# Layernorm scale and shift of a spatial-gating unit moved behind its position-mixing matmul

## The diff under test

V becomes only (v - mean) * rstd. Gamma, a per-partition column in the mixed layout, and RT = beta x rowsum(W) + bias are applied on the way out of PSUM, in a pass into a new fp32 buffer TMP; the product with U then reads TMP. RT is computed once a stage by small matmuls from the transposed weights. The transposes of the weights now stand behind the v projection. The bias matmul of each block and the broadcast loads of gamma and beta are gone; gamma comes with the parameter table.

```diff
-        DMA("sp", GLN, sgu_ln_g[j].partition_broadcast(128), [], [bGB])
-        DMA("sp", BLN, sgu_ln_b[j].partition_broadcast(128), [], [bGB])
+        DMA("sp", BROW[0:1, :], sgu_ln_b[j:j + 1, :], [], [bBROW])
         DMA("sp", BST[0:1, :, :], sgu_bs[j:j + 1, :, :], [], [bBST])
         DMA("sp", WSS, sgu_ws[j].rearrange("g p q -> p g q"), [], [bWSS])
-        bk, bb = next_bank()
-        for g in range(4):
-            TR(bk[:, g * 128:(g + 1) * 128], WSS[:, g, :], IDENT[:], [bWSS, bIDENT], [bb])
-        ACOPY(WST.rearrange("p g n -> p (g n)"), bk[:], [bb], [bWST])
...
             P.add("dve", (lambda o_, i_: (lambda e: e.bn_aggr(out=o_, in_=i_)))(MVT[:, t, :], STT6[:, t, :]), [bSMV], [bSMV])
+        bk, bb = next_bank()
+        for g in range(4):
+            TR(bk[:, g * 128:(g + 1) * 128], WSS[:, g, :], IDENT[:], [bWSS, bIDENT], [bb])
+        ACOPY(WST.rearrange("p g n -> p (g n)"), bk[:], [bb], [bWST])
+        bk, bb = next_bank()
+        for g in range(4):
+            MM(bk[0:1, g * 128:(g + 1) * 128], ONESB[:, 0:1], WST[:, g, :], True, True, [bONES, bWST], [bb])
+        ACOPY(RS[0:1, :, :].rearrange("p g n -> p (g n)"), bk[0:1, :], [bb], [bRS])
+        bk, bb = next_bank()
+        for g in range(4):
+            MM(bk[:, g * 128:(g + 1) * 128], BROW[0:1, g * 128:(g + 1) * 128], RS[0:1, g, :], True, False, [bBROW, bRS], [bb])
+            MM(bk[:, g * 128:(g + 1) * 128], ONES[0:1, :], BST[0:1, g, :], False, True, [bONES, bBST], [bb])
+        VCOPY(RT.rearrange("p g n -> p (g n)"), bk[:], [bb], [bRT])
         ACT(SDT, MVT[:, :, 1], AF.Sqrt, [bSMV], [bSMV], bias=EPS)
         P.add("dve", lambda e: e.reciprocal(out=SDT, in_=SDT), [bSMV], [bSMV])
         for t in range(NT):
-            vg = VG[:, t, :]
-            TS(vg, vg, MVT[:, t, 0:1], SDT[:, t:t + 1], ALU.subtract, ALU.mult, [bVG[t], bSMV], [bVG[t]])
-            TT(vg, vg, GLN, ALU.mult, [bVG[t], bGB], [bVG[t]])
-            TT(V[:, t, :], vg, BLN, ALU.add, [bVG[t], bGB], [bV[t]])
+            TS(V[:, t, :], VG[:, t, :], MVT[:, t, 0:1], SDT[:, t:t + 1], ALU.subtract, ALU.mult, [bVG[t], bSMV], [bV[t]])
...
             for b in range(NB):
                 bk, bb = next_bank()
-                MM(bk[:], ONES[0:1, :], BST[0:1, g, :].unsqueeze(1).broadcast_to([1, 4, 128]), True, False,
-                   [bONES, bBST], [bb])
                 for i in range(4):
                     t = 4 * b + i
-                    MM(bk[:, i * 128:(i + 1) * 128], V[:, t, gsl], WST[:, g, :], False, i == 3, [bV[t], bWST], [bb])
-                TT(YAB[:, 4 + g, blk(b)], bk[:], U[:, blk(b)], ALU.mult, [bb, bU], [bYAB[4 + g][b]])
+                    MM(bk[:, i * 128:(i + 1) * 128], V[:, t, gsl], WST[:, g, :], True, True, [bV[t], bWST], [bb])
+                ti = (g * NB + b) % 2
+                tmp = TMP[:, ti, :]
+                STT(tmp.rearrange("p (i n) -> p i n", i=4), bk[:].rearrange("p (i n) -> p i n", i=4), gcol,
+                    RT[:, g, :].unsqueeze(1).broadcast_to([128, 4, 128]), ALU.mult, ALU.add, [bb, bPT, bRT], [bTMP[ti]])
+                TT(YAB[:, 4 + g, blk(b)], tmp, U[:, blk(b)], ALU.mult, [bTMP[ti], bU], [bYAB[4 + g][b]])
```

More of the change, by code:

```diff
@@ L36 @@
 R_H0 = 424
+R_SGUG = 440
 NROWS = 512
@@ L774, in even_mixer @@
         SMV = bigf(o, 128); o += 128
-        GLN = bigf(o, 512); o += 512
-        BLN = bigf(o, 512); o += 512
+        BROW = bigf(o, 512); o += 512
+        RS = bigf(o, 512).rearrange("p (g n) -> p g n", g=4); o += 512
+        RT = bigf(o, 512).rearrange("p (g n) -> p g n", g=4); o += 512
+        TMP = bigf(o, 1024).rearrange("p (i n) -> p i n", i=2); o += 1024
         BST = bigf(o, 512).rearrange("p (g n) -> p g n", g=4); o += 512
@@ L779, in even_mixer @@
         WST = bigb(o, 256).rearrange("p (g n) -> p g n", g=4); o += 256
+        assert o <= 24576, o
         bV = [fenced("V%d" % t) for t in range(NT)]
-        bU = fenced("U"); bVG = [fenced("VG%d" % t) for t in range(NT)]; bSMV = fenced("SMV"); bGB = fenced("GLNBLN"); bBST = fenced("BST"); bWSS = fenced("WSS"); bWST = fenced("WST")
-        DMA("sp", GLN, sgu_ln_g[j].partition_broadcast(128), [], [bGB])
-        DMA("sp", BLN, sgu_ln_b[j].partition_broadcast(128), [], [bGB])
+        bU = fenced("U"); bVG = [fenced("VG%d" % t) for t in range(NT)]; bSMV = fenced("SMV"); bBROW = fenced("BROW"); bBST = fenced("BST"); bWSS = fenced("WSS"); bWST = fenced("WST")
+        bRS = fenced("RS"); bRT = fenced("RT"); bTMP = [fenced("TMP0"), fenced("TMP1")]
+        DMA("sp", BROW[0:1, :], sgu_ln_b[j:j + 1, :], [], [bBROW])
         DMA("sp", BST[0:1, :, :], sgu_bs[j:j + 1, :, :], [], [bBST])
         DMA("sp", WSS, sgu_ws[j].rearrange("g p q -> p g q"), [], [bWSS])
-        bk, bb = next_bank()
-        for g in range(4):
-            TR(bk[:, g * 128:(g + 1) * 128], WSS[:, g, :], IDENT[:], [bWSS, bIDENT], [bb])
-        ACOPY(WST.rearrange("p g n -> p (g n)"), bk[:], [bb], [bWST])
         STT6 = SMV[:, 0:72].rearrange("p (t k) -> p t k", t=NT)
@@ L807, in even_mixer @@
         for t in range(NT):
-            vg = VG[:, t, :]
-            TS(vg, vg, MVT[:, t, 0:1], SDT[:, t:t + 1], ALU.subtract, ALU.mult, [bVG[t], bSMV], [bVG[t]])
-            TT(vg, vg, GLN, ALU.mult, [bVG[t], bGB], [bVG[t]])
-            TT(V[:, t, :], vg, BLN, ALU.add, [bVG[t], bGB], [bV[t]])
+            TS(V[:, t, :], VG[:, t, :], MVT[:, t, 0:1], SDT[:, t:t + 1], ALU.subtract, ALU.mult, [bVG[t], bSMV], [bV[t]])
         for g in range(4):
             gsl = slice(g * 128, (g + 1) * 128)
+            gcol = PT[:, R_SGUG + j * 4 + g:R_SGUG + j * 4 + g + 1]
             for b in range(NB):
@@ L1095 @@
     base[R_LAM:R_LAM + 16] = np.asarray(lru_lam, f32).reshape(16, 128)
+    base[R_SGUG:R_SGUG + 8] = np.asarray(sgu_ln_g, f32).reshape(8, 128)
     in_maps = []
```

## The computation

```python
def layer_norm(x, g, b):
    ...
    return ((xf - mu) * lax.rsqrt(var + LN_EPS) * g + b).astype(x.dtype)

def sgu_mixer(u, v, g, b, ws, bs):
    B_, S = u.shape[:2]
    u = jax.nn.gelu(u)
    v = layer_norm(jax.nn.gelu(v), g, b)
    vc = v.reshape(B_, S // CHUNK, CHUNK, SGU_GROUPS, SGU_GROUP_DIM)
    mix = jnp.einsum('gpq,bcqgd->bcpgd', ws, vc) + bs.T[None, None, :, :, None]
    return u * mix.reshape(B_, S, D_SGU)
```

## Where the time went without the edit

| what | value |
|---|---|
| two runs | 2806.61 and 2840.51 us, median 2823.56 us |
| profiled execution, its own time | 2808.19 us |
| its span on the slowest core | 2806.6 us |
| busy: TensorE, VectorE, ScalarE | 82%, 43%, 29% |
| chain that ended last: PE, DVE, DMA | 69%, 14%, 6% |
| mean granted TensorE clock | 0.898 |
| granted clock, 1640 to 1670 us | 0.61 |
| PE busy, 1640 to 1670 us | 16.48 of 30 us |

### One profiled run, no edit

How to read it: one execution, slowest core, us unless ns; L and a number is a source line. 1 busy time by engine, 2 the same in 40 slices (tenths; PEclk the granted TensorE clock), 3 DMA queues, 4 the chain that set the end, 5 groups by cost and what they waited for, 6 DMA issues and landing times.

```text
span 2806.6 us, 30476 instructions; the slowest of 8 cores (2790.1 to 2806.6 us)
## 1 busy us (share of the span) xinstructions
PE 2288.4 (82%) x10874; PEld 1037.1 (37%) x11069; DVE 1215.8 (43%) x1533; ACT 810.3 (29%) x1215; POOL 149.1 (5%) x150
## 2 busy tenths in 40 slices
PE   4455887999958979999945479789998688899995
PEld 3122333444323434444312134344443233344443
DVE  2575364521252374421457654643113525552136
ACT  2573043320221152310228522523012213432011
POOL 1100000011000000010000000000100000000000
PEclk7677798999979989999967679899999899999997
DMA  9651224679141026578130203076764101136402
GB/s 185 91 77 27 30 30 60 91 97 100 15 78 61 1 31 91 91 91 90 21 44 0 41 1 57 4 120 91 91 60 60 49 30 30 30 46 61 46 1 91
DMA packets 252677, 162.19 MB, mean 58 GB/s; under 512 B 138258, under 2 KB 248946, under 8 KB 252532
## 3 DMA queue, kind: packets, MB, share of 16 engines
q0 software_dynamic: 235776, 134.75, 37.0%
q1 hardware_dynamic: 16756, 25.48, 2.8%
HBM read 288.63 MB, written 6.34 MB: 105 GB/s over the span
## 4 chain that ended last, share of the span: by engine, by line
PE 69%; DVE 14%; DMA 6%; issue 5%; ACT 5%; DVEq 0%; POOL 0%; SPq 0%; ACTq 0%; POOLq 0%
PE pb L303 69%; DVE XS L321 6%; DVE BIG L321 3%; DMA RING<-w_ada 2%; DMA RING<-ffn_w 2%; ACT BIG L309 2%; ACT HB L309 2%; DVE BIG L492 1%; DVE BIG L336 1%; DVE XS L327 1%; DVE BIG L327 1%; ACT BIG L312 1%; DMA BIG<-pd 1%; DVE BIG L318 0%; DVE BIG L714 0%
## 5 line engine op out<-in xcount | busy, mean ns | idle before, releaser
L303 PE MATMUL pb<-HB,RING 128*128 128x512 bf16 x3568 | 836.7, 394 | 72.3 <-DMA RING<-ffn_w 22.5
L303 PE MATMUL pb<-BIG,RING 128*128 128x512 bf16 x3763 | 831.4, 380 | 6.1 <-issue 1.3
L303 PEld LDWEIGHTS pb<-HB,RING 128*128 128x128 bf16 x3648 | 366.3, 101 | 530.6 <-issue 138.6
L303 PEld LDWEIGHTS pb<-BIG,RING 128*128 128x128 bf16 x3840 | 375.4, 98 | 452.5 <-issue 7.1
L336 DVE SCALAR_TENSOR_TENSOR BIG<-pb,BIG 128x512 bf16<-128x512 f32 (+1 forms) x400 | 273.5, 690 | 377.8 <-ACT BIG L309 354.3
L309 ACT ACTIVATE BIG<-pb 128x512 bf16<-128x512 f32 (+1 forms) x432 | 257.8, 597 | 568.5 <-PE pb L303 559.1
L336 DVE SCALAR_TENSOR_TENSOR XS<-pb,MOD,XS 128x512 f32<-128x512 f32 x192 | 142.3, 748 | 556.2 <-PE pb L303 546.1
L303 PE MATMUL pb<-BIG 128*128 128x512 bf16 (+1 forms) x817 | 193.4, 385 | 176.8 <-ACT BIG L312 113.2
L303 PE MATMUL pb<-XS,ONES 128*128 128x512 f32 x384 | 213.9, 640 | 0.3
L303 PEld LDWEIGHTS pb<-BIG 128*128 128x128 bf16 x832 | 80.7, 102 | 301.7 <-issue 226.6
L309 ACT ACTIVATE HB<-XS 128x512 bf16<-128x512 f32 x64 | 40.2, 628 | 516.6 <-PE pb L303 485.4
(11 more groups left out here) (86 smaller groups left out, 1124.0 us busy)
## 6 DMA issues: line engine op xcount, KB each, us to landing
RING<-ffn_w POOLq DMA_DIRECT2D x64, 1024.0 KB, 10.3
RING<-w_ada POOLq DMA_DIRECT2D x48, 1024.0 KB, 14.8
RING<-w_in_ab POOLq DMA_DIRECT2D x8, 1024.0 KB, 10.7
BIG<-pd SPq DMA_DIRECT2D x4, 2048.0 KB, 9.6
BIG<-xin SPq DMA_DIRECT2D x12, 512.0 KB, 17.1
yout<-BIG SPq DMA_DIRECT2D x12, 512.0 KB, 3.6
RING<-w_out_ab POOLq DMA_DIRECT2D x4, 1024.0 KB, 9.6
RING<-w_out_c POOLq DMA_DIRECT2D x4, 1024.0 KB, 10.3
```

What stands on the lines that cost most here:

```text
L303: P.add("pe", lambda e: e.matmul(out, lhsT=lhsT, rhs=rhs, start=start, stop=stop), reads, writes)
```

## On the chip

Run time went down by 4.0%.

The changed kernel took 2707.61 us (median of 11 runs, 2700.5 to 2989.55) against 2818.5 us (10 runs, 2806.2 to 3176.76) for the kernel before: ratio 0.9602, 95% interval 0.9564 to 0.964. The medians include runs in which a die ran at a lower clock; the ratio leaves them out. The profiled execution took 2701.86 us against 2808.19, 106.3 us less.

A forecast was written before the change was run, and what follows sets the result against it. It took TensorE's waits in both spatial-gating stages, for late-loaded weights and VectorE's rebuild of V, as the bound. Gains of 20, 13 and 12 us less 3 make 42 us a stage, 84 in two: 2807 to 2723 us, range 2704 to 2750.

The forecast's parts named there:

- 20 us earlier: Head of each stage: with the transposes moved, the v projection ends near 1611 instead of 1630.8, 20 us won.
- its five free banks: Start of the v projection: five free PSUM banks take it from about 1584 to about 1595; ScalarE can drain from 1599.
- win 13 us: From the v projection's end to the first group's last mix: about 16 us instead of 29 us, 13 us won.
- the sum of 16 us: First group after the v projection: serial chain about 8 us, then twelve normalisations with gaps about 7.5 us more.
- nine bias matmuls of 1.3 us: Other three groups of a stage: nine fp32 bias matmuls of about 1.3 us leave TensorE, 12 us won.
- 3 us for a lower clock: Loss taken off the stage's gains: short stalls keep the clock at its lower level, about 3 us.
- the doubled VectorE epilogue: Each group: VectorE passes of 0.69 us go from one to two, 4.2 us a group, hidden under 6.5 us of TensorE work.
- the way not to be faster: Fenced buffers, new chain and doubled epilogue give back all but the bias: about 2795 us; within 2% 0.08, slower 0.02.
- the shift reaches the end: After the stages: later stages are released by buffers, so the 84 us won in two stages should reach the end.
- 42 us a stage: Total per spatial-gating stage: 20, 13 and 12 us won, about 3 us lost; 84 us in two stages.

## Afterwards

### Why the prediction was right, and where it was too small

The main cause: each of the two spatial-gating stages lost 51.4 us (111.4 to 60.0, 110.6 to 59.2 us), because TensorE hardly waits in them any more and its work there is shorter. In the second stage it was idle for 39.2 us before and 6.9 us after; its busy time fell from 71.4 to 52.4 us, as the bias matmuls are gone and its granted clock averaged 0.88 in place of 0.73. The two stages are 102.8 of the 106.3 us between the profiled executions, 2808.19 and 2701.86 us. Three parts make it up. Each undone alone in the changed kernel lengthened the two stages: the transposes put back first by 24.0 us, V in three passes by 40.8, the bias matmuls put back by 43.4. The sum is 108.2, not 102.8, because the parts are not independent: what one gives depends on the others.

- The prediction said that the v projection, no longer behind transposes that wait for a load, would end 20 us earlier in a stage. It ended 18.6 us earlier in the second stage and 17.0 in the first; in the second the wait of 22.99 us before the transposes is gone, and 5.17 us for a free PSUM bank came in its place, which the prediction had counted in with its five free banks. The kernel before with this order alone took 2773.49 us, 34.7 us less: the order is a cost of its own. With the transposes put back first in the changed kernel only 24.0 us returned, for two reasons. The weights then land about 4 us sooner than in the kernel before, as the broadcast loads of gamma and beta no longer stand ahead of them, and the new chain of copies and row sums is shorter (by 3.6 us in the second stage, 1.2 in the first).
- It said that dropping the two VectorE passes per tile would win 13 us between the v projection and the last mix of the first group, net of the new chain. It won 15.3 in the second stage and 17.0 in the first, and with three passes put back the kernel took 2744.31 us; TensorE then waits 1.8 us for each of nine of twelve tiles. But the path was not quite the one in the sum, which put 7.5 us of normalisations behind 8 us of chain and left out the first u projection, which TensorE runs between the chain and the mixes. In the second stage of the changed kernel TensorE took 5.6 us for the chain (1557.54 to 1563.18) and 7.5 for that u projection, partly at the lower clock; the normalisations ran beside it and ended at 1569.85, 0.8 us before it. That the sum of 16 us came near the measured 13.8 is in part luck: the two paths happen to be nearly equal.
- It said that nine bias matmuls of 1.3 us would give 12 us in the last three groups, and took off 3 us for a lower clock. This term failed, by size and by the sign of its second half: it gave 17.5 us (35.0 to 17.5). The granted clock there was 0.79 before and 1.00 after. With one-row fp32 matmuls put back the stretch was 35.0 us again at 0.79, with full-row bf16 matmuls of nearly the same length in their place 27.2 us at 1.00. So about 10 us are their time (1.05 us each at the upper clock; the 1.3 us are a mean that has some at the lower clock in it) and 7 us the clock, nearly all of it in the u projections behind them. The rows of before showed it: TensorE busy 34.80 of 34.90 us at a clock of 0.79.
- It said that the doubled VectorE epilogue hides under TensorE. It does: VectorE works 12.42 of 17.50 us there, and no matmul of those groups waits. So the way not to be faster that it named, in which the single U buffer lets the epilogue pace every group, did not come about. Its price of 2795 us takes off 12 us for the bias matmuls of one stage only; with both stages it would have been 2783 us.
- It said that the shift reaches the end, as later stages are released by buffers: 106.3 us at the end against 102.8 in the stages.

So 42 us a stage were forecast, 2723 us in all, and 51.4 came: the difference is the 8.5 us of the last groups, and small differences of opposite sign in the other two parts. The measured 2707.61 us lies inside the range of 2704 to 2750 us, but only 3.6 us above its lower end.

### What to carry to other kernels

An instruction that waits for a late load holds up all that stands behind it in its engine's queue: put work that is ready ahead of it (34.7 us here for four transposes and a copy moved in the kernel before), and issue the load itself ahead of those that are needed later (4 us a stage here). An affine step (a scale and a shift) that a matmul can pass through may cost less behind the matmul than ahead of it: here VectorE was hidden behind it, while ahead of it TensorE waited for nine of twelve tiles, 40.8 us in two stages. And read the granted clock beside the busy share of a stretch: a fully busy TensorE at 0.79 had 7 us of 35 to give back here.

### What the runs showed of the hardware that was not expected

The profile shows no idle time of TensorE in stretches in which its clock fell. With three one-row fp32 matmuls between the u projections of each group it was busy 35.00 of 35.00 us and was granted 0.79; with five full-row bf16 matmuls in place of each it was busy 27.20 of 27.20 us and was granted 1.00. Where the clock fell, what came before were one-row matmuls alternating with mixes; the next 24 matmuls of a u projection took 7.03 to 8.10 us in place of 5.34. The fp32 type alone does not do it. Behind the output projection the same kernels run fp32 matmuls of all 128 rows by 512 columns, alternating with bf16 ones, without a pause; there the clock stays at 1.00, and the 64 matmuls that follow run at the upper level (0.216 us each). In the kernel with the one-row matmuls put back, from the timeline and from the stretches:

```profile
325.26 1.02 PE L304 MATMUL pb<-XS,ONES 128*128 128x512 f32 x2
326.12 0.38 PE L304 MATMUL pb<-BIG,ONESB 128*128 128x512 bf16 x1
326.33 1.02 PE L304 MATMUL pb<-XS,ONES 128*128 128x512 f32 x2
...
333.85 13.98 PE L304 MATMUL pb<-BIG,RING 128*128 128x512 bf16 x64
```

```profile
260.50:295.90 35.40, 35.40 (x129) 13.21 (x127) 11.94 (x17) 5.37 (x9) 1.75 (x2) 0.78 0.01 1
325.30:333.80 8.50, 8.50 (x25) 3.69 (x24) 0.75 (x1) 3.77 (x6) 0.00 (x0) 1.00 0.01 2
```

The first stretch is the last three groups of the first stage, with the one-row matmuls; the second, in the same execution, the full-row fp32 ones. This leaves the single row as the likely cause. One-row matmuls in bf16, or with an operand that is not broadcast over the columns, were not tried in such a stretch, so that is not shown.

The Trainium skill, "TensorE: Matmul & The Clock Gate", section "What's actually happening", says that the clock follows how busy the engine has been recently. The stretches of waiting agree: the granted clock averaged 0.58 in the 23.00 us before the transposes of the kernel before. Taken as the busy share of the profile, the rule does not hold for the one-row matmuls, 0.79 at full occupancy; here the measurement decides.
